# Mixer and cross layer in a finer order, with the decay product in split passes

## The edit

- The product with the 16 decay columns (`g_alr`), made of full float32 operands in two sweeps, becomes three fp32r passes like the others; VectorE splits its small weight after the feed-forward.
- On TensorE a value product (`m_v`) goes ahead of the turned keys (`g_kT`), the first z product ahead of the gated output (`g_o`), and the probabilities of the block attention are turned in two halves with a z product after each. The z product that followed the weighted values goes ahead of them.
- The memory norm (`norm5`) is turned between the second and third piece of the mixer's output product, not after the fourth.
- `norm6` takes its banks one at a time, and the cross scores wait for the queries by pairs of heads.
- The queues of VectorE and ScalarE are put in the order that fits, and the two steps of `norm7` on ScalarE change places.

```diff
-                ("m_q", ["v"]), ("g_a", ["v"]), ("m_q", ["v"]), ("m_k", ["v"] * 2), ("g_kT", ["v"]), ("g_att", ["v"] * 2),
-                ("m_v", ["a"]), ("g_kv", ["v"] * 2), ("m_v", ["a"]), ("g_o", ["a"] * 2)]
-             + [("z", ["v"]), ("moba_s", ["v"] * 4), ("z", ["v"]), ("moba_s", ["v"] * 4), ("z", ["v"] * 3), ("g_oT", ["v"] * 2),
-                ("z", ["v"]), ("moba_pt", VA * 4), ("z", ["v"]), ("moba_o", ["v"] * 2), ("z", ["v"]), ("proj_g", ["v"] * 4), ("proj_m", ["v"] * 4),
+                ("m_q", ["v"]), ("g_a", ["v"]), ("m_q", ["v"]), ("m_k", ["v"] * 2), ("m_v", ["a"]), ("g_kT", ["v"]), ("g_att", ["v"] * 2),
+                ("m_v", ["a"]), ("g_kv", ["v"] * 2), ("z", ["v"]), ("g_o", ["a"] * 2)]
+             + [("moba_s", ["v"] * 4), ("z", ["v"]), ("moba_s", ["v"] * 4), ("z", ["v"] * 3), ("g_oT", ["v"] * 2),
+                ("z", ["v"]), ("moba_pt", VA * 2), ("z", ["v"]), ("moba_pt", VA * 2), ("z", ["v"]), ("moba_o", ["v"] * 2), ("proj_g", ["v"] * 4), ("proj_m", ["v"] * 4),
...
@@ ScalarE
-            piece_hi_part("proj_g", 0)
-            gate(4)
             for i in range(2):
                 out_hi_part("g_oT", i, 2 * i)
+            gate(4)
+            piece_hi_part("proj_g", 0)
+            gate(5)
+            pt_odd("moba", PT2, 384, 4)
             piece_hi_part("proj_g", 1)
-            gate(5)
-            pt_odd("moba", PT2, 384)
+            gate(6)
+            pt_odd("moba", PT2, 384, 8, 5)
             piece_hi_part("proj_m", 0)
-            gate(6)
+            gate(7)
             for i in range(2):
                 out_hi_part("moba_o", i, 4 + 2 * i)
             piece_hi_part("proj_m", 1)
-            gate(7)
             norm_sq(5, mem_raw)
...
+            norm_columns_split(5, HTm_hi)
             piece_hi_part("c_q", 0)
-            norm_columns_split(5, HTm_hi)
             norm_sq(6, X)
...
+            norm_columns(7)
             norm_sq(7, X)
-            norm_columns(7)
@@ TensorE
-                banks = [open_tile(pe, f"norm{n}", i) for i in range(4)]
+                late = n == 6
+                banks = [bank(f"norm{n}", i) if late else open_tile(pe, f"norm{n}", i) for i in range(4)]
...
+                    if late and tb == kt % 2 == 0:
+                        open_tile(pe, f"norm{n}", kt // 2)
...
             b = open_tile(pe, "g_alr", 0)
-            for part in (HT_hi, HT_lo):
-                for kt in range(KT):
-                    ins = pe.matmul(b[0:16, 0:T], alr_w[:, kt, :], part[:, kt, :].bitcast(F32),
-                                    start=(part is HT_hi and kt == 0), stop=(part is HT_lo and kt == KT - 1))
+            for kt in range(KT):
+                ins = three_passes(b[0:16, 0:T], (alr_hi[:, kt, :], alr_lo[:, kt, :]),
+                                   (HT_hi[:, kt, :], HT_lo[:, kt, :]), kt == 0, kt == KT - 1)
...
             feature_major_split("m_k", 2)
+            token_major_split("m_v", 1)
 
             pe.wait_ge(gla_in, 1)
             b = open_tile(pe, "g_kT", 0)
...
-            token_major_split("m_v", 1)
+            token_major_split("m_v", 1, first=1)
             wait_emptied(pe, "g_kT", 0)
...
-            token_major_split("m_v", 1, first=1)
+            feature_major_split("z", 1)
             pe.wait_ge(gla_st, 1)
...
-            for part in range(2):
-                feature_major_split("z", 1, first=part)
-                scores("moba", moba_q, moba_k, range(4 * part, 4 * part + 4))
+            scores("moba", moba_q, moba_k, range(4))
+            feature_major_split("z", 1, first=1)
+            scores("moba", moba_q, moba_k, range(4, 8))
             feature_major_split("z", 3, first=2)
             pe.wait_ge(gla_out, 1)
...
             feature_major_split("z", 1, first=5)
-            turn_probs("moba", S2, (probs, 1))
-            feature_major_split("z", 1, first=6)
+            for part in range(2):
+                turn_probs("moba", S2, (probs, 1), range(4 * part, 4 * part + 4))
+                feature_major_split("z", 1, first=6 + part)
             weighted_values("moba", PT2, lambda h, kb: m_v[:, kb, 64 * h:64 * h + 64])
-            feature_major_split("z", 1, first=7)
...
-            output_part_split("mix_out", range(4), 0, 0, 3, HT_hi, lambda kt: HT_lo[:, kt, :], merged)
+            output_part_split("mix_out", range(2), 0, 0, 3, HT_hi, lambda kt: HT_lo[:, kt, :], merged)
+            norm(5, wait=False)
+            output_part_split("mix_out", range(2, 4), 2, 0, 3, HT_hi, lambda kt: HT_lo[:, kt, :], merged)
             owe()
-            norm(5, wait=False)
             feature_major_split("mem_k", 2, HTm_hi, HTm_lo, after="norm5")
             norm(6, wait=False)
             feature_major_pair(6, (("c_q", 0), ("c_q", 1)))
-            for name in ("mem_k", "c_q"):
-                wait_all_emptied(pe, name)
+            wait_all_emptied(pe, "mem_k")
             for h in range(MEM_HEADS):
+                if h % 2 == 0:
+                    wait_emptied(pe, "c_q", h // 2)
@@ VectorE
             glu(1)
+            ve.wait_ge(misc_loaded, 16 * MISC_LOADS)
+            o.done(ve.tensor_copy(alr_hi[:, :, :], alr_w))
+            o.done(ve.tensor_tensor(alr_lo[:, :, :], alr_w, alr_hi[:, :, :].bitcast(F32), ALU.subtract))
...
             ins.then_inc(gla_in, 1)
-            piece_lo_part("z", 0)
             by_root("m_k", 1, m_k[:, 2:4, :])
             empty("g_kT", 0, g_kl, 2)
+            piece_lo_part("z", 0)
...
+            by_root("z", 0, sig[0])
+            masked_scores("moba", S2, moba_bias, range(4))
             wait_emptied(ve, "g_o", 1)
...
-            by_root("z", 0, sig[0])
-            masked_scores("moba", S2, moba_bias, range(4))
             piece_lo_part("z", 4)
...
-            piece_lo_part("z", 6)
             ve.wait_ge(v_order, o.count)
...
                              ALU.mult).then_inc(gla_out, 1)
             by_root("z", 3, sig[3])
-            piece_lo_part("z", 7)
             normalise(S2, 8, spans, 1)
+            piece_lo_part("z", 6)
             by_root("z", 4, sig[4])
-            piece_lo_part("proj_g", 0)
             for i in range(2):
                 out_lo_part("g_oT", i, 2 * i, mixer_lo[:, 2 * i:2 * i + 2, :])
+            piece_lo_part("z", 7)
             by_root("z", 5, sig[5])
+            pt_even("moba", PT2, 384, 4)
+            piece_lo_part("proj_g", 0)
+            by_root("z", 6, sig[6])
+            pt_even("moba", PT2, 384, 8, 4)
             piece_lo_part("proj_g", 1)
-            pt_even("moba", PT2, 384)
-            by_root("z", 6, sig[6])
+            by_root("z", 7, sig[7])
             piece_lo_part("proj_m", 0)
             for i in range(2):
                 out_lo_part("moba_o", i, 4 + 2 * i, mixer_lo[:, 4 + 2 * i:6 + 2 * i, :])
-            by_root("z", 7, sig[7])
             piece_lo_part("proj_m", 1)
+
+            norm(5, mem_raw)
...
             for i in range(2):
                 piece_lo_part("mem_k", i)
-            norm(5, mem_raw)
+            norm_columns_split(5, HTm_hi, HTm_lo)
             piece_lo_part("c_q", 0)
             add_residual(4)
-            norm_columns_split(5, HTm_hi, HTm_lo)
             piece_lo_part("c_q", 1)
             norm(6, X)
```

More of the change, by code:

```diff
@@ L189, in build @@
         cols = sb("cols", [P, COLS])
+        fixed_byte = next_byte()
         fixed = sb("fixed", [P, 2304])
@@ L279, in build @@
         GE, GH, HB = at(8192, 2, 512), at(9216, 2, 512), at(10240, 2, 512)
+        alr_hi, alr_lo = (sb_over(f"alr_{part}", [P, KT, 16], fixed_byte, 128 * i) for i, part in enumerate(("hi", "lo")))
         piece_hi = sb_over("piece_hi", [P, HI_SLABS, PIECE], ring_byte, PIECE * (SLABS - HI_SLABS))
@@ L752, in softmax_exp, with pt_odd @@
                 return ins
-            def pt_odd(name, PT, n, heads=8):
-                for h in range(1, heads, 2):
+            def pt_odd(name, PT, n, heads=8, first=1):
+                for h in range(first, heads, 2):
                     empty(name + "_pt", h, PT[:, h, :], n=n)
@@ L1173, in norm @@
                 order = [(tb, kt) for tb in range(2) for kt in range(KT)]
-                if raw:
+                if raw or late:
                     order = [(tb, 2 * i + kk) for i in range(4) for tb in range(2) for kk in range(2)]
@@ L1610, in _ @@
             b = open_tile(pe, "g_alr", 0)
-            for part in (HT_hi, HT_lo):
-                for kt in range(KT):
-                    ins = pe.matmul(b[0:16, 0:T], alr_w[:, kt, :], part[:, kt, :].bitcast(F32),
-                                    start=(part is HT_hi and kt == 0), stop=(part is HT_lo and kt == KT - 1))
-                    if part is HT_hi and kt == 0:
-                        pay_piece(ins)
+            for kt in range(KT):
+                ins = three_passes(b[0:16, 0:T], (alr_hi[:, kt, :], alr_lo[:, kt, :]),
+                                   (HT_hi[:, kt, :], HT_lo[:, kt, :]), kt == 0, kt == KT - 1)
+                if kt == 0:
+                    pay_piece(ins)
```

(8 more changed lines are left out.)

## What the kernel has to compute

```python
def mixer(h, rel_bias, w_in, w_alpha_up, b_alpha, g_gla_head, w_proj_gla, w_proj_moba, w_out):
    proj = h @ w_in
    q_g, k_g, v_g, r_g, a_lr, q_m, k_m, v_m, z_g, z_m = jnp.split(proj, SPLIT_POINTS, axis=-1)
    log_a = jax.nn.log_sigmoid((a_lr @ w_alpha_up + b_alpha)) / GLA_TAU      # a_lr: 16 columns
    o_g = gla_chunked(q_g, k_g, v_g, log_a)          # 4 heads, chunks of 64 tokens
    o_g = rmsnorm_2(o_g, g_gla_head).reshape(B, S, GLA_V) * jax.nn.silu(r_g)
    o_m = moba_attention(q_m, k_m, v_m, rel_bias)    # 8 heads of 64
    merged = jax.nn.sigmoid(z_g) * (o_g @ w_proj_gla) + jax.nn.sigmoid(z_m) * (o_m @ w_proj_moba)
    return merged @ w_out

def memory_attention(h, mem_n, w_cq, w_ckv, w_co):
    q = (h @ w_cq).reshape(B, S, MEM_HEADS, MEM_DH)  # 4 heads of 128
    k, v = split(mem_n @ w_ckv)
    p = softmax(q @ k.T * MEM_DH ** -0.5)
    return (p @ v).reshape(B, S, MEM_W) @ w_co

def second_block(x, mem, ...):
    mem_n = rmsnorm_2(mem, g_mem)
    x = x + mixer(rmsnorm_2(x, g_mix), ...)
    x = x + memory_attention(rmsnorm_2(x, g_cross), mem_n, ...)
    x = x + hier_moe(rmsnorm_2(x, g_moe), ...)       # 32 experts, 2 of one group for each token
    return rmsnorm_2(x, g_final)
```

## Where the time went without the edit

| | before |
|---|---|
| time, median of 3 | 1372.24 us (1370.58 to 1373.09) |
| profiled execution, its own time / span | 1372.19 us / 1370.1 us |
| PE busy | 1174.2 us (86%) |
| DVE busy | 675.5 us (49%) |
| ACT busy | 468.8 us (34%) |
| HBM over the span | 250 GB/s |
| chain that ended last | PE 57%, DMA 23%, DVE 12%, ACT 3% |

### One profiled run, no edit

One profiled execution on the slowest core, in us unless ns is written; L12 is line 12 of the kernel. 1 busy time (PEld: TensorE's weight loads), 2 busy tenths in 40 slices (PEclk: granted clock), 3 DMA queues, 4 the chain that ended last, 5 costly groups with the idle time before them and its releaser, 6 DMA issues.

```text
span 1370.1 us, 19871 instructions
## 1 busy us (share of the span) xinstructions
PE 1174.2 (86%) x8160; PEld 923.8 (67%) x8160; DVE 675.5 (49%) x960; ACT 468.8 (34%) x599; POOL 24.5 (2%) x82
## 2 busy tenths in 40 slices
PE   6989999999999999999999899999575675647655
PEld 5887999999998999999899798974131221213221
DVE  7997575556688575556376757642010110101012
ACT  5546243334656343334444644441010010101001
POOL 2210000000000000000000000000000000000000
PEclk9989999999999999999999999999887888988788
DMA  9623365555534365556643444889999999999995
GB/s 252 133 57 105 111 215 185 184 184 184 175 134 138 109 215 185 184 184 212 195 124 124 154 154 162 361 368 387 420 422 421 422 422 422 422 422 422 423 420 215
DMA packets 137017, 343.41 MB, mean 251 GB/s; under 512 B 9819, under 2 KB 99037, under 8 KB 112373
## 3 DMA queue, kind: packets, MB, share of 16 engines
q1 hardware_dynamic: 135292, 337.96, 65.8%
q0 software_dynamic: 1552, 4.47, 1.8%
q10 hardware_dynamic: 104, 0.02, 0.0%
HBM read 339.80 MB, written 2.62 MB: 250 GB/s over the span
## 4 chain that ended last, share of the span: by engine, by line
PE 57%; DMA 23%; DVE 12%; ACT 3%; issue 2%; SPq 2%; POOL 0%; DVEq 0%; ACTq 0%; POOLq 0%
PE ps L1315 14%; PE ps L1317 14%; PE ps L1316 14%; DMA ring<-in_w_exp_down_dram 11%; DMA ring<-in_w_exp_up_dram 11%; PE ps L1857 4%; PE ps L1832 4%; DVE piece_lo L2032 2%; SPq L529 1%; ACT piece_hi L777 1%; PE ps L1333 1%; PE ps L1340 1%; PE ps L1335 1%; PE ps L1182 1%; PE ps L1455 1%
## 5 line engine op out<-in xcount | busy, mean ns | idle before, releaser
L2032 DVE TENSOR_TENSOR piece_lo<-ring,piece_hi 128x2048 fp32r<-128x2048 f32 x118 | 267.0, 2285 | 76.7 <-ACT piece_hi L777 76.1
L777 ACT ACTIVATE piece_hi<-ring 128x2048 fp32r<-128x2048 f32 x118 | 223.0, 1912 | 193.1 <-PE ps L1317 151.3
L1315 PE MATMUL ps<-HT_hi,piece_hi 128*128 128x256 f32 x1008 | 286.6, 284 | 0.0
L1316 PE MATMUL ps<-HT_lo,piece_hi 128*128 128x256 f32 x1008 | 285.4, 283 | 0.0
L1317 PE MATMUL ps<-HT_hi,piece_lo 128*128 128x256 f32 x1008 | 285.3, 283 | 0.0
L1832 PE MATMUL ps<-ring,arena 128*32 128x512 f32 x992 | 141.4, 723 | 86.6 <-DMA ring<-in_w_exp_up_dram 66.5
L1315 PEld LDWEIGHTS ps<-HT_hi,piece_hi 128*128 128x128 f32 x1008 | 193.7, 192 | 2.1 <-issue 1.1
L1316 PEld LDWEIGHTS ps<-HT_lo,piece_hi 128*128 128x128 f32 x1008 | 193.7, 192 | 0.9
L1317 PEld LDWEIGHTS ps<-HT_hi,piece_lo 128*128 128x128 f32 x1008 | 193.7, 192 | 0.0
L1832 PEld LDWEIGHTS ps<-ring,arena 128*32 128x32 f32 x992 | 39.1, 129 | 182.7 <-issue 182.1
L1857 PE MATMUL ps<-ring,arena 128*32 128x512 f32 x464 | 76.4, 775 | 53.4 <-DMA ring<-in_w_exp_down_dram 53.4
(11 more groups left out here) (455 smaller groups left out, 1821.3 us busy)
## 6 DMA issues: line engine op xcount, KB each, us to landing
ring<-in_w_exp_gate_dram SPq DMA_DIRECT2D x64, 1024.0 KB, 18.7
ring<-in_w_exp_up_dram SPq DMA_DIRECT2D x60, 1024.0 KB, 17.6
ring<-in_w_exp_down_dram SPq DMA_DIRECT2D x58, 1024.0 KB, 16.7
ring<-in_ffn_w_gate_dram SPq DMA_DIRECT2D x22, 1024.0 KB, 5.8
ring<-in_ffn_w_up_dram SPq DMA_DIRECT2D x22, 1024.0 KB, 5.4
ring<-in_ffn_w_down_dram SPq DMA_DIRECT2D x22, 1024.0 KB, 7.4
ring<-in_w_in_dram SPq DMA_DIRECT2D x20, 1024.0 KB, 5.2
ring<-in_odd_w_in_dram SPq DMA_DIRECT2D x12, 1024.0 KB, 5.2
```

Source lines behind the costliest of these rows:

```text
L777: act.activation(piece_hi[:, h % HI_SLABS, :], ring[:, k % RING, :], ACT.Copy).then_inc(hi_made, 1)
L1315: pe.matmul(out, sh, mh, start=start, stop=False, skip_group_check=True)
L1316: pe.matmul(out, sh, ml, start=False, stop=False, skip_group_check=True)
L2032: ve.tensor_tensor(piece_lo[k % RING][:, :], ring[:, k % RING, :], piece_hi[:, h % HI_SLABS, :].bitcast(F32), ALU.subtract).then_inc(split, 1)
```

## A guess before measuring

It took TensorE, and in places the VectorE and ScalarE chain feeding it, as the bound. Savings of 4.1 + 1.6 + 4.1 + 1.4 + 3 = 14.2 us, less 1.5 us, gave 1359.5 us, range 1352 to 1367.

## On the chip

Change in run time: -1.1%.

| | before | after |
|---|---|---|
| time, median | 1371.4 us (1370.3 to 1373.1, 4 runs) | 1355.7 us (1355.6 to 1356.0, 4 runs) |
| ratio | | 0.9888, 95% interval 0.9876 to 0.9900 |
| profiled execution, its own time / span | 1372.19 / 1370.1 us | 1355.75 / 1353.5 us |
| first cross score product, from the span's start | 875.0 us | 855.2 us |
| first product of an expert with a streamed weight | 922.5 us | 905.6 us |

What follows compares the result with a forecast made beforehand.

Steps and rivals of the forecast that it cites:

- The decay product: Mixer, TensorE: 32 products taking 7.0 us become 24 split passes taking 2.9 us, 4.1 us gone.
- The wait for the gated keys: Mixer, TensorE: the 1.6 us wait to turn the gated keys goes, a value product standing ahead of it.
- The probabilities in halves: Block attention: waits of 1.9 and 2.2 us at the turned probabilities; most of that 4.1 us goes.
- 3 us of clock: Around the turned probabilities: 7 us at half speed lose 3.5 us of work; 3 us come back with the waits gone.
- The memory norm: Mixer's output product: the 1.4 us wait for the memory columns goes, since they are made under that product.
- The deduction of 1.5 us: Taken off the sum for new TensorE waits at the gated output and at the root of the cross norm.
- The other side: Reordered VectorE and ScalarE queues cause six or seven new 2.2 us waits, giving 1376 us; chance of slower 0.04.

## Review

### Why the prediction held, and where it missed

The main cause of the 15.7 us is that TensorE's own queue is the path through the mixer and the cross layer. The change took work and waits out of it, and with the waits the stretches at half clock behind them. The expert stage behind only moved forward: from its first product with a streamed weight to the end of the span it took 447.7 us before and 447.9 us after. Parts undone one at a time in the changed kernel cost 4.4 us (the decay product), 2.5 us (the value product ahead of the gated keys), 7.8 us (the probabilities in halves) and 2.0 us (the memory norm inside the output product); one part, undone, gained 1.5 us. Together that is 15.2 us of the 15.7. That it comes so near is in part luck. The profiled executions of all five variants had a fall of the clock, for 1.5 or 3 us, behind a wait of 1.9 us at the second half of the block attention's scores, where that of the changed kernel had none, and the parts that were not undone took away waits too. The traces themselves, up to the first cross score product, differ by 19.8 us: 4.1 us for the decay product, 9.3 us of waits, and 6.4 us for two falls of the clock and for TensorE's new starts behind the waits. Of this, 2.9 us are given back at the router.

- **The decay product, forecast 4.1 us: right.** It was priced by the spacing of the split passes, 0.12 us, for 24 products; the trace after has 2.7 us for them against 7.0 us. (What the prediction calls 32 products of 0.22 us are 16 products in 32 records; the 7.0 us are the same.) Undone alone it cost 4.4 us, and put alone into the kernel before it gained 5.2 us (3.2 to 6.6 us). VectorE's chain did not eat it: TensorE's next wait was 1.9 us with and without it in the changed kernel, as that chain starts from the same product and comes later with it.
- **The wait for the gated keys, forecast 1.6 us: right in mechanism.** Undone alone, a wait of 1.8 us came back, TensorE's stretch around it took 2.0 us more and the kernel 2.5 us; the rest is within what the clock does from run to run.
- **The probabilities in halves, forecast 4.1 us of waits and 3 us of clock: the waits right, the clock a little high.** Turned in one go again, TensorE waited 2.1 + 2.2 us, its stretch took 7.0 us more, and the kernel 7.8 us. So some 2.5 us are the clock's. The prediction made 3.5 us of lost work out of 7 us at half speed; but TensorE was waiting for 1.9 us of them, so that time stood in the sum twice, as a wait and as lost work. Here the Trainium skill, page TensorE: Matmul & The Clock Gate, section "HAM oscillation — how this bites in real kernels", charges for throttled time the share one minus the ratio of the two clocks, which is one half. The trace gives a little less: at half clock the split passes start every 0.21 us against 0.12 us, and in the run with the last norm's steps in the old order a fall of 6.8 us, with TensorE busy through nearly all of it, made its stretch 2.9 us longer, not 3.4.
- **The memory norm, forecast 1.4 us: right.** Put back behind the output product, it cost 2.0 us, with the 1.4 us wait back in the trace and 1.8 us more in its stretch.
- **The deduction of 1.5 us for new waits at the gated output and at the cross norm: wrong places.** TensorE waited 1.4 us for the gated output before and does not after: VectorE's split of the seventh z piece, which waits 4.8 us for ScalarE, now stands behind it, and the gated output is ready 5.8 us before TensorE comes. The 0.9 us at the cross norm are gone as well. The new waits stand elsewhere, 1.9 us at the second half of the scores and 3.1 us at the ranking of the experts.
- **What the sum left out.** The clock fell twice in the mixer before, and only one fall was counted; the other, at the gated keys, cost some 3 us. The waits of 1.4 us at the gated output, 0.9 and 0.4 us at the cross norm and 0.9 us at the cross scores went as well. Against it stands what was not foreseen: the 1.9 us at the scores, and the router. There ScalarE now copies the last norm's columns ahead of the sums of squares. TensorE starts the router product 2.0 us after the norm's turn, not 2.9, but VectorE starts the root 4.9 us after it, not 2.5, and the ranking waits 3.1 us. With the old order alone the wait is gone and the kernel took 1354.2 us, 1.5 us less in the median, with one of four runs against it. These misses partly cancel, and that is luck: the forecast of 1359.5 us was 3.8 us too high and still inside its range.
- **The other side.** The six or seven new waits did not come. Their price was added up wrong too: seven waits of 2.2 us on 1359.5 us give 1374.9 us, not 1376.

The 2.9 us given back at the router show in the timeline of TensorE after:

```profile
898.12 0.64 PE L1773 MATMUL ps<-arena 128*128 128x32 f32 x2 [3.06 <-DVE arena L2649]
...
901.59 3.40 PE L1786 MATMUL ps<-arena,XN 128*128 128x128 f32 x16
905.59 3.64 PE L1840 MATMUL ps<-ring,arena 128*32 128x512 f32 x32 [0.61 <-ACT arena L1112]
```

and before:

```profile
917.58 0.41 PE L1765 MATMUL ps<-arena 128*128 128x32 f32 x2 [0.35 <-DVE arena L2636]
...
919.81 2.02 PE L1778 MATMUL ps<-arena,XN 128*128 128x128 f32 x16 [0.24 <-DVE arena L2671]
922.45 1.92 PE L1832 MATMUL ps<-ring,arena 128*32 128x512 f32 x16 [0.61 <-ACT arena L1109]
```

Behind the 3.1 us wait the ranking products take 0.64 us a pair instead of 0.41, and the 16 gathering products 3.40 us instead of 2.02: the clock has fallen to half. From the ranking to the first expert product it is 7.5 us against 4.9. The ranking itself comes no later behind the turn of the norm, 11.2 us against 11.1, so nearly all that is given back lies behind it.

What stays open: what the z product ahead of the gated output, the banks that the cross norm takes one by one and the queries by pairs are worth each, as they were not run alone; what the order of the last norm's steps costs, since two executions with the changed order took 48.8 and 48.9 us from the cross scores to the first expert product, as long as one with the old order (48.6 us), and the others over 50; and in what share of executions the clock falls behind a given wait.

### What to carry to other kernels

When one engine's queue is the path, price a reordering by the waits in that queue plus the stretch at half clock behind each, counting of this stretch only the time in which the engine works, and look for every such stretch in the profile, not only the one beside the largest wait: here waits of 4.3 us were worth 7.0. Work on the path that also feeds the side chain was saved whole here, since the chain moved with it. Before swapping two steps on a side engine, see which of their results is needed last: the columns came 1 us sooner and the root made the ranking wait 3 us.

### What the runs showed of the hardware

Equal waits do not cost equally. The same program up to that point, with the same 1.9 us wait and TensorE busy for 1.13 and 1.14 of the same 3 us, kept the granted clock at 1.00 in one execution and fell to 0.50 in another, for 2.8 us. Over all six profiled executions with this wait the clock fell in five. The keys' wait of 1.6 us brought a fall in the kernel before, and 1.8 us brought none in the profiled execution of either variant that kept it. The Trainium skill, page TensorE: Matmul & The Clock Gate, section "What's actually happening", says that the window over which activity is judged runs freely and does not start with the kernel; these traces agree with that, though they do not prove it. So a forecast should carry such a fall as a chance, not as a fixed term.

A full float32 product stands in the profile as two: the 8 of a sweep, 16 columns by 256 over 128 rows, are 16 records, 0.22 us apart, so 0.44 us each. An fp32r product of the same shape follows the next after 0.11 us. Three split passes (24 products, 2.7 us) therefore beat two float32 sweeps (16 products in 32 records, 7.0 us).
